# Splitting the experts' gate matrix, beside the down matrix, into one-pass products

## The chip, the cores and the metric

One core of one Trainium2 chip runs the whole program. The metric is the device time of one execution in microseconds, median of several runs. A profile of one execution shows what each engine did: PE (TensorE), DVE (VectorE), ACT (ScalarE), POOL (GpSimd) and SP (SyncE, which issues the weight loads here). Smaller is better.

## The reference, cut to what matters

The model has two layers over 512 tokens of width 1024: an attention layer and a convolution layer, each followed by a mixture of 16 experts, of which every token takes two. All is float32. The part that the change touches:

```
def moe(x, w_router, router_bias, w_gate, w_up, w_down):
    ...
    for e in range(N_EXPERTS):
        hid = jax.nn.silu(xt @ w_gate[e]) * (xt @ w_up[e])
        y = y + gates[:, e:e + 1] * (hid @ w_down[e])
    return y.reshape(b, s, d)
```

Gate and up are 1024 x 512, down is 512 x 1024. The gates are zero but for the two experts of a token, so the kernel computes each expert for its own tokens alone.

## The kernel before, in words

Every engine has its own program, written out by hand in order, and the engines meet through semaphores that count up. Sixteen experts follow each other in a fixed pattern, twice (once per layer).

For each expert a tile of up to 128 token rows is used. GpSimd gathers them from `xs` in HBM (`gather`, L1762 to L1773) into `xg`, one of two buffers; TensorE transposes them into two PSUM banks (`rows_T`, L798); ACT and DVE copy one bank each to `xgT` (L1109 and L1481), which has two buffers. `gate_up` (L810) multiplies the rows with the gate matrix into bank 0 and with the up matrix into bank 1, 8 products of 128x128 by 128x512 each, in plain float32: such a product is four passes through the array, in two instructions. ACT takes silu of bank 0 (L1115), DVE multiplies by bank 1 (`hidden`, L1488), TensorE transposes the result (`hidden_T`, L822).

`down` (L828) is done with three one-pass products (type float32r) in the place of each four-pass one: both operands are split into a high part, rounded, and a low part, the rest, and high x high, high x low and low x high are summed. ACT copies the hidden rows to `hidT_hi` and the down matrix to `down_hi` in four quarters (L1121 to L1132); DVE subtracts to get `hidT_lo` and writes the low part of the matrix over the matrix itself in the ring (L1495 to L1503). The result of down lies in banks 5 and 6. ACT copies one and DVE the other to `y_sb` (`rows_out`, L1134 and L1505), and GpSimd scatters it to `Y` in HBM (L1775 to L1786).

The order of TensorE in one turn (L857 to L862) is gate and up of expert e, transposes of the rows of e+1, down of e-1, transposes of the hidden rows of e. ACT's order (L1159 to L1163) is silu of e, row copy of e+1, y copy of e-1, hidden copy and down copies of e. DVE's (L1526 to L1530) is alike. GpSimd's order (L1798 to L1803) is gather of e+2, scatter of e, so a gather stands behind the scatter of the expert three before it.

The weights go through a ring of six slots of 2 MB (128 partitions of 16 KB). SP loads them in the order gate, up, down of each turn (L545 to L557), and a load waits until the matrix six places before it in the ring has been used.

When the run of experts ends, a check for tiles of more than 128 rows follows (`more_tiles`); it finds none for these inputs. Before the experts comes the routing on DVE, whose last steps (`rest_of_routing`, L1446) run beside the first expert.

Of the kernel before, what the change touches and what calls it, by code (L numbers as in the profile page):

```python
# [29 lines left out]
F32 = mybir.dt.float32  # L30
# [8 lines left out]
D = 1024  # L39
# [101 lines left out]
def trunk(nc, x, w_in_attn, w_out_attn, rel_bias, rpb_2d, w_pw1, b_pw1, w_dw, b_dw, conv_ln_g,  # L141
# [3 lines left out]
    with ctx:  # L145
# [56 lines left out]
        xgT = at(32, 2 * D).rearrange("p (b k n) -> p b k n", b=2, k=KD)  # L202
# [6 lines left out]
        down_hi = one_pass_at("down_hi", arena_base, 4096).rearrange("p (k n) -> p k n", k=KE)  # L209
# [77 lines left out]
        def filled(eng, c, i=None):  # L287
# [17 lines left out]
            "xt_mm": 32, "xt_cpA": 16, "xt_cpV": 16, "gu_mm": 32, "silu": 16, "hid": 16, "ht_mm": 16, "ht_cp": 16, "ht_lo": 16,  # L305
            "dn_hi": 64, "dn_lo": 64,
            "dn_mm": 32, "y_cpA": 16, "y_cpV": 16, "y_in0": 32, "y_in1": 32, "y_in2": 32, "y_in3": 32,
# [169 lines left out]
        def down_chunk(l, e):  # L477
            return MOE[l] + (47 if e == 15 else 4 + 3 * e)
# [4 lines left out]
        def reader_done(c):  # L483

            if c < NP:
                return S["proj_mm"], ITEM_END[c // 2]
            if c < NP + 2:
                return L[0]["mo_mm"], L[0].value("mo_mm", 7 + c - NP)
            if CONV <= c < CONV + 4:
                return S["pw1_mm"], (7, 8, 15, 16)[c - CONV]  # L490
            if CONV + 4 <= c < CONV + 6:
                return L[1]["mo_mm"], L[1].value("mo_mm", 7 + c - CONV - 4)
            l = 0 if c < CONV else 1
            p = c - MOE[l]

            if p < 2:
                name, v = "gu_mm", p + 1
            elif p == 47:
                name, v = "dn_mm", 32
            else:  # L500
                n, which = divmod(p - 2, 3)
                name, v = ("dn_mm", 2 * n + 2) if which == 2 else ("gu_mm", 2 * (n + 1) + which + 1)
            return L[l][name], L[l].value(name, v)
# [15 lines left out]
        def _(sp):  # L519
# [11 lines left out]
            def experts(l):  # L531
# [13 lines left out]
                with sp.Fori(0, ROUNDS) as i:  # L545
                    for u in range(2):
                        n = 2 + u
                        for which in range(3):
                            c = base + 2 + 3 * n + which

                            if which == 2:
                                m.wait(sp, "dn_mm", 2 * (n - 2) + 2, i, 4)
                            else:
                                m.wait(sp, "gu_mm", 2 * (n - 1) + which + 1, i, 4)
# [38 lines left out]
        def _(pe):  # L593
# [201 lines left out]
            def experts(l):  # L795
                m, base = L[l], MOE[l]

                def rows_T(e, i=None):  # L798
# [3 lines left out]
                    if e > 0:  # L802
                        m.wait(pe, "xt_cpA", e, i, 2)
                        m.wait(pe, "xt_cpV", e, i, 2)
# [5 lines left out]
                def gate_up(e, i=None):  # L810
                    m.wait(pe, "xt_cpA", e + 1, i, 2)
                    m.wait(pe, "xt_cpV", e + 1, i, 2)
                    if e > 0:
                        m.wait(pe, "hid", e, i, 2)
                    c = base + (3 * e - 1 if e else 0)
                    for half in range(2):
                        filled(pe, c + half, i)
                        for k in range(KD):
                            ins = mm(ps[half][:, :], xgT[:, e % 2, k, :], slot(c + half)[:, k, :], k == 0, k == KD - 1)
                        ins.then_inc(m["gu_mm"], 1)  # L820
# [7 lines left out]
                def down(e, i=None):  # L828
                    m.wait(pe, "ht_cp", e + 1, i, 2)
                    if e > 0:  # L830
                        m.wait(pe, "y_cpA", e, i, 2)
                        m.wait(pe, "y_cpV", e, i, 2)
                    m.wait(pe, "ht_lo", e + 1, i, 2)
                    w_lo = slot_part(down_chunk(l, e), KE)
                    for k in range(KE):
                        m.wait(pe, "dn_hi", KE * e + k + 1, i, 2 * KE)
                        m.wait(pe, "dn_lo", KE * e + k + 1, i, 2 * KE)
                        for half in range(2):
                            n = slice(half * 512, (half + 1) * 512)
                            terms = [(hidT_hi, down_hi), (hidT_hi, w_lo), (hidT_lo, down_hi)]  # L840
                            for a, (x_part, w_part) in enumerate(terms):
                                ins = mm(ps[5 + half][:, :], x_part[:, k, :], w_part[:, k, n],
                                         k == 0 and a == 0, k == KE - 1 and a == 2)
                            if k == KE - 1:
                                ins.then_inc(m["dn_mm"], 1)
# [26 lines left out]
            def more_tiles(l):  # L872
                m = L[l]
                m.wait(pe, "nover", 1)
                m.wait(pe, "y_cpA", NE)
                m.wait(pe, "y_cpV", NE)
                n = pe.value_load(nover_i[0:1, 0:1], min_val=0, max_val=NOVER)
                om = ometa.rearrange("p (k t c) -> p k t c", k=2, t=NT)
                with pe.If(n > 0):
                    with pe.Fori(0, n) as j:  # L880
# [10 lines left out]
                        for half in range(2):  # L891
                            m.wait(pe, "o_w", 16 * (half + 1), j, 48)
                            for k in range(KD):
                                ins = mm(ps[half][:, :], xgT[:, 0, k, :], over_w.rearrange("p (k n) -> p k n", k=KD)[:, k, :],
# [83 lines left out]
        def _(act):  # L978
# [127 lines left out]
            def experts(l):  # L1106
                m = L[l]

                def rows_copy(e, i=None):  # L1109
                    m.wait(act, "xt_mm", 2 * e + 1, i, 4)  # L1110
                    if e >= 2:
                        m.wait(act, "gu_mm", 2 * (e - 1), i, 4)
                    copy(xgT[:, e % 2, 0:4, :], ps[2][:, :].rearrange("p (k n) -> p k n", k=4)).then_inc(m["xt_cpA"], 1)

                def silu(e, i=None):  # L1115
                    m.wait(act, "gu_mm", 2 * e + 1, i, 4)
# [4 lines left out]
                def hidden_copy(e, i=None):  # L1121
                    m.wait(act, "ht_mm", e + 1, i, 2)
                    if e >= 1:
                        m.wait(act, "dn_mm", 2 * e, i, 4)
                    copy(hidT_hi, ps[4][:, :].rearrange("p (k n) -> p k n", k=KE)).then_inc(m["ht_cp"], 1)

                    c = down_chunk(l, e)
                    filled(act, c, i)
                    if e == 0:
                        m.wait(act, "idx_mm", len(STAGES))  # L1130
                    for k in range(KE):
                        copy(down_hi[:, k, :], slot(c, KE)[:, k, :]).then_inc(m["dn_hi"], 1)  # L1132
# [12 lines left out]
                rows_copy(0)  # L1145
                silu(0)
                rows_copy(1)
                hidden_copy(0)
                silu(1)
                rows_copy(2)  # L1150
                rows_out(0)
                hidden_copy(1)
                silu(2)
                rows_copy(3)
                rows_out(1)
                hidden_copy(2)

                with act.Fori(0, ROUNDS - 1) as i:
                    for e in (3, 4):  # L1159
                        silu(e, i)  # L1160
                        rows_copy(e + 1, i)
                        rows_out(e - 1, i)
                        hidden_copy(e, i)  # L1163
                for e in (13, 14):
                    silu(e)
                    rows_copy(e + 1)
                    rows_out(e - 1)
                    hidden_copy(e)
                silu(15)
                rows_out(14)  # L1170
                hidden_copy(15)
# [91 lines left out]
        def _(dve):  # L1263
# [182 lines left out]
            def rest_of_routing(l):  # L1446
                m = L[l]
                slots(l, 1)
                slots(l, 2)
# [15 lines left out]
                rows_from_slots(l, 1)  # L1465
# [12 lines left out]
            def experts(l):  # L1478
                m = L[l]

                def rows_copy(e, i=None):  # L1481
                    m.wait(dve, "xt_mm", 2 * e + 2, i, 4)
                    if e >= 2:
# [399 lines left out]
```

## Time and profile before

| what | value |
|---|---|
| median of 3 runs | 1403.93 us (1400.19 to 1405.15) |
| span of the profiled execution | 1403.2 us |
| PE busy | 1252.2 us, 89% of the span |
| DVE, ACT, POOL busy | 641.5, 377.8, 173.0 us |
| DMA | 280.65 MB moved, mean 200 GB/s |

The span runs from the first to the last instruction. A line of a timeline names its start in us from the start of the span, its duration, the engine, the line of the program, what is written and read, and in brackets how long the engine had been idle and for whom. The two expert stages lie at about 350 to 700 us and 1013 to 1368 us.

### The profile page before, as it was taken

To read this page: it belongs to the slowest core of one execution; us is meant where nothing else is said; L and a number is where in the kernel's file an instruction comes from. 1 tells how busy PE (TensorE), PEld (TensorE's weight loads), DVE (VectorE), ACT (ScalarE), POOL (GpSimd) and SP (SyncE) were. 2 spreads that over 40 slices of the span, in tenths; PEclk is the share of its full clock that TensorE was granted. 3 is DMA by queue.
4 is the path that set the end of the run, shared out by engine and by line. 5 is a ranking of instruction groups with operands and counts; after the bars stand their busy time and mean duration, and the time that the engine had idled before them with its cause. 6 is when DMAs were issued, how large, how long until landed. Compare 5 with 4: busy or idle time off the path is not lost.

```text
span 1403.2 us, 12585 instructions
## 1 busy us (share of the span) xinstructions
PE 1252.2 (89%) x4421; PEld 745.6 (53%) x4421; DVE 641.5 (46%) x1024; ACT 377.8 (27%) x603; POOL 173.0 (12%) x198
## 2 busy tenths in 40 slices
PE   6999999995999999999619999889599999999960
PEld 5799766553466556556314444335445555655540
DVE  5222145443542333334283999944444333333327
ACT  4221155312232332233142111130213223223312
POOL 3000000001010111111071000000101111111104
PEclk9999999996999999999858999989699999999985
DMA  9653410214488988999830110201459898899613
GB/s 266 218 187 120 183 58 1 90 43 175 176 323 334 335 322 333 337 339 310 296 139 30 60 60 11 110 0 53 165 184 323 319 332 321 325 340 331 252 41 156
DMA packets 60161, 280.65 MB, mean 200 GB/s; under 512 B 8593, under 2 KB 11329, under 8 KB 51748
## 3 DMA queue, kind: packets, MB, share of 16 engines
q1 hardware_dynamic: 42864, 234.89, 46.3%
q0 software_dynamic: 13696, 31.32, 6.6%
q10 hardware_dynamic: 3556, 13.87, 2.8%
q8 instruction: 26, 0.43, 0.1%
q14 instruction: 19, 0.15, 0.0%
HBM read 273.52 MB, written 28.02 MB: 215 GB/s over the span
## 4 chain that ended last, share of the span: by engine, by line
PE 74%; DVE 16%; DMA 6%; issue 2%; ACT 1%; POOL 0%; POOLq 0%; SPq 0%; ACTq 0%; DVEq 0%
PE ps L595 68%; DVE arena L1683 8%; DMA arena<-xs,arena 4%; PE ps L807 2%; PE ps L698 2%; DVE x_tok L1631 1%; PE ps L825 1%; DVE x_tok L1634 1%; DMA Y<-arena 1%; DVE mv L1623 1%; DMA arena<-Y 1%; DMA arena<-in_x_dram 1%; PE ps L604 1%; DVE stats L1347 0%; DVE stats L1348 0%
## 5 line engine op out<-in xcount | busy, mean ns | idle before, releaser
L595 PE MATMUL ps<-ring,arena 128*128 128x512 f32 x1152 | 507.8, 600 | 8.1 <-ACT arena L1248 6.5
L595 PEld LDWEIGHTS ps<-ring,arena 128*128 128x128 f32 x1152 | 219.0, 193 | 273.2 <-issue 271.6
L980 ACT ACTIVATE arena<-ps 128x512 f32<-128x512 f32 (+3 forms) x73 | 42.5, 585 | 408.2 <-PE ps L807 231.9
L1503 DVE TENSOR_TENSOR ring_part<-ring,down_hi 128x1024 fp32r<-128x1024 f32 x128 | 148.6, 1220 | 8.1 <-ACT down_hi L980 8.1
L1493 DVE TENSOR_TENSOR arena<-ps,arena 128x512 f32<-128x512 f32 x32 | 22.1, 691 | 228.1 <-issue 151.9
L980 ACT ACTIVATE down_hi<-ring 128x1024 fp32r<-128x1024 f32 x128 | 124.3, 1046 | 0.0
L1683 DVE SCALAR_TENSOR_TENSOR arena<-arena 128x512 f32<-128x512 f32 x181 | 121.1, 745 | 0.0
L595 PE MATMUL ps<-x_feat,ring 128*128 128x512 f32 x256 | 114.0, 605 | 0.3 <-issue 0.3
L595 PE MATMUL ps<-down_hi,hidT_hi 128*128 128x512 f32 x256 | 105.1, 410 | 6.0 <-DVE ring_part L1503 6.0
L595 PE MATMUL ps<-down_hi,hidT_lo 128*128 128x512 f32 x256 | 101.9, 398 | 0.0
L595 PE MATMUL ps<-ring_part,hidT_hi 128*128 128x512 f32 x256 | 101.7, 397 | 0.0
L1783 POOL DMA_INDIRECT Y<-arena x32 | 33.4, 1045 | 529.0 <-DVE arena L1509 495.2
L1509 DVE COPY arena<-ps 128x512 f32<-128x512 f32 x32 | 22.1, 690 | 153.1 <-PE ps L595 153.1
L595 PE MATMUL ps<-arena 128*128 128x4 bf16 (+5 forms) x358 | 85.6, 376 | 4.2 <-DVE arena L1437 3.9
L595 PEld LDWEIGHTS ps<-x_feat,ring 128*128 128x128 f32 x256 | 49.7, 194 | 63.0 <-issue 62.5
L595 PE MATMUL ps<-x_hi,ring_part 128*128 128x512 f32 x288 | 71.7, 403 | 3.0 <-DVE ring_part L1282 3.0
L595 PEld LDWEIGHTS ps<-x_hi,ring_part 128*128 128x128 f32 x288 | 56.2, 196 | 15.8 <-issue 3.8
L595 PEld LDWEIGHTS ps<-arena 64*128 64x128 f32 (+2 forms) x358 | 41.4, 155 | 42.9 <-issue 37.5
L595 PEld LDWEIGHTS ps<-down_hi,hidT_hi 128*128 128x128 f32 x256 | 49.3, 193 | 16.3 <-issue 6.9
L1282 DVE TENSOR_TENSOR ring_part<-ring,ring_part 128x1024 fp32r<-128x1024 f32 x24 | 29.1, 1221 | 62.5 <-ACT ring_part L980 62.4
L595 PE MATMUL ps<-ring,x_feat 128*128 128x512 f32 x128 | 55.6, 594 | 0.4 <-ACT x_feat L980 0.4
L595 PEld LDWEIGHTS ps<-down_hi,hidT_lo 128*128 128x128 f32 x256 | 49.2, 192 | 10.8
(189 smaller groups left out, 1239.8 us busy)
## 6 DMA issues: line engine op xcount, KB each, us to landing
ring<-in_w_gate_dram SPq DMA_DIRECT2D x32, 2048.0 KB, 9.4
ring<-in_w_up_dram SPq DMA_DIRECT2D x32, 2048.0 KB, 8.8
ring<-in_w_down_dram SPq DMA_DIRECT2D x32, 2048.0 KB, 9.3
ring<-in_w_pw_dram SPq DMA_DIRECT2D x6, 2048.0 KB, 10.4
ring<-in_w_in_attn_dram SPq DMA_DIRECT2D x5, 2048.0 KB, 13.7
arena<-Y ACTq DMA_DIRECT2D x16, 512.0 KB, 7.1
bias_rep<-bias_one ACTq DMA_DIRECT2D x1, 4608.0 KB, 18.0
ring<-in_w_out_attn_dram SPq DMA_DIRECT2D x2, 2048.0 KB, 11.0
```

What stands on the lines that cost most here:

```text
L595: return pe.matmul(out_, lhsT, rhs, start=first, stop=last)
L604: ins = pe.transpose(ps[6 + half][:, k * P:(k + 1) * P], x_tok[:, t, 4 * half + k::8], ident[:, :])
L698: ins = pe.transpose(ps[4 + n % 2][:, P * (b - b0):P * (b - b0 + 1)], probs[:, u % 4, P * b:P * (b + 1)], ident[:, :])
L807: ins = pe.transpose(ps[2 + half][:, k * P:(k + 1) * P], xg[:, par, 4 * half + k::8], ident[:, :])
L825: ins = pe.transpose(ps[4][:, k * P:(k + 1) * P], hid[:, k * P:(k + 1) * P], ident[:, :])
L980: return act.activation(out_, in_, ACT.Copy)
L1282: tt(lo, w, hi.bitcast(F32), ALU.subtract).then_inc(S["w_lo"], 1)
L1493: tt(hid, ps[1][:, :], sig, ALU.mult).then_inc(m["hid"], 1)
L1503: tt(slot_part(c, KE)[:, k, :], slot(c, KE)[:, k, :], down_hi[:, k, :].bitcast(F32), ALU.subtract).then_inc(m["dn_lo"], 1)
L1509: dve.tensor_copy(y_sb[:, e % 2, 512:1024], ps[6][:, :]).then_inc(m["y_cpV"], 1)
L1683: ins = stt(sums[j % 2], u[:, j:j + SEQ], taps[:, c, j:j + 1], sums[j % 2], ALU.mult, ALU.add)
L1783: pool.indirect_dma_start(out=Y[l], out_offset=bass.IndirectOffsetOnAxis(ap=curs[:, 2 + par:3 + par], axis=0), in_=y_sb[:, par, :], in_off ...
```

## The change

The gate matrix joins the down matrix: TensorE does it with three one-pass products. The up matrix keeps its four-pass products, on a plain copy of the rows. For that:

- the rows of an expert are stored three times, each in a single buffer: `x_rows` (plain), `xgT_hi` and `xgT_lo`. ACT makes the first two for both banks (four copies, `rows_high`), DVE the third (`rows_low`);
- ACT copies the gate matrix to a high buffer, in two halves of 128x2048, and DVE writes its low part over the matrix in the ring. The down matrix goes in halves too, to a buffer of its own. The gate's high buffer lies over `x_feat`, which is free during the experts;
- both halves of the y copy are ACT's, at the start of the turn two experts later (`rows_out(e - 2)`), behind `down_high` and `hidden_high` of the turn before;
- one semaphore, `w_mm`, counts halves of matrices used, in TensorE's order;
- at the start of a stage the picks, the row splits and the index rows of the routing are in another order on DVE.

TensorE's order of products and GpSimd's order are unchanged.

```diff
                 def gate_up(e, i=None):
...
+                    w_lo = slot_part(base + gate_at(e))
+                    for h in range(2):
+                        m.wait(pe, "e_lo", 2 * gate_split(e) + h + 1, i, 8)
+                        w_hi = hi_half(False, h).rearrange("p (k n) -> p k n", k=4)
+                        for k in range(4 * h, 4 * h + 4):
+                            mm(ps[0][:, :], xgT_hi[:, k, :], w_hi[:, k - 4 * h, :], k == 0, False)
+                            mm(ps[0][:, :], xgT_hi[:, k, :], w_lo[:, k, :], False, False)
+                            ins = mm(ps[0][:, :], xgT_lo[:, k, :], w_hi[:, k - 4 * h, :], False, k == KD - 1)
+                        ins.then_inc(m["w_mm"], 1)
+                    filled(pe, base + up_at(e), i)
+                    for k in range(KD):
+                        ins = mm(ps[1][:, :], x_rows[:, k, :], slot(base + up_at(e))[:, k, :], k == 0, k == KD - 1)
+                        if k % 4 == 3:
+                            ins.then_inc(m["w_mm"], 1)
...
+                def gate_high(e, i=None):
+
+                    c = base + gate_at(e)
+                    filled(act, c, i)
+                    for h in range(2):
+                        if e >= 1:
+                            m.wait(act, "w_mm", 2 * gate_at(e - 1) + h + 1, i, 12)
+                        copy(hi_half(False, h), slot(c, 1)[:, 0, HALF * h:HALF * (h + 1)]).then_inc(m["e_hi"], 1)
+
+                def down_high(e, i=None):
+
+                    c = base + down_at(e)
+                    filled(act, c, i)
...
+                    for h in range(2):
+                        if e >= 1:
+                            m.wait(act, "w_mm", 2 * down_at(e - 1) + h + 1, i, 12)
+                        copy(hi_half(True, h), slot(c, 1)[:, 0, HALF * h:HALF * (h + 1)]).then_inc(m["e_hi"], 1)
...
                 def rows_out(e, i=None):
-                    m.wait(act, "dn_mm", 2 * e + 1, i, 4)
+                    m.wait(act, "w_mm", 2 * down_at(e) + 2, i, 12)
                     if e >= 2:
                         m.wait(act, f"s_done{e % 2}", 16 * (e // 2), i, 16)
-                    copy(y_sb[:, e % 2, 0:512], ps[5][:, :]).then_inc(m["y_cpA"], 1)
...
+                    for half in range(2):
+                        copy(y_sb[:, e % 2, 512 * half:512 * (half + 1)], ps[5 + half][:, :]).then_inc(m["y_cp"], 1)
+
+                def expert(e, i=None):
+
+                    if e >= 2:
+                        rows_out(e - 2, i)
+                    gate_high(e + 1, i)
+                    silu(e, i)
+                    rows_high(e + 1, i)
+                    down_high(e, i)
+                    hidden_high(e, i)
...
             def experts(l):
...
+                def expert(e, i=None):
+
+                    gate_low(e + 1, i)
+                    hidden(e, i)
+                    rows_low(e + 1, i)
+                    down_low(e, i)
+                    hidden_low(e, i)
+
+                gate_low(0)
+                slots(l, 1)
+                rows_low(0)
+                slots(l, 2)
                 rest_of_routing(l)
+                gate_low(1)
                 hidden(0)
...
                     column(idxs, at_e, curs[:, 2 + par:3 + par])
-                    m.wait(pool, "y_cpA", e + 1, i, 2)
-                    m.wait(pool, "y_cpV", e + 1, i, 2)
+                    m.wait(pool, "y_cp", 2 * e + 2, i, 4)
                     pool.sem_inc(S["passed"], 1)
```

## Rows read from the trace of the kernel before

**Rows 1.** The page: busy time by engine, and the chain that ended last.

```profile
PE 1252.2 (89%) x4421; PEld 745.6 (53%) x4421; DVE 641.5 (46%) x1024; ACT 377.8 (27%) x603; POOL 173.0 (12%) x198
...
PE 74%; DVE 16%; DMA 6%; issue 2%; ACT 1%; POOL 0%; POOLq 0%; SPq 0%; ACTq 0%; DVEq 0%
```

**Rows 2.** Windows, layer 0 (stretch, length, busy per engine, clock, DMA share, GB/s).

```profile
558.30:578.80 20.50, 20.50 (x69) 11.83 (x69) 7.47 (x9) 6.17 (x8) 3.06 (x4) 1.00 0.91 334
...
sum 266.90, PE 266.90 PEld 154.18 DVE 96.23 ACT 80.19 POOL 40.86; mean PE 20.53 PEld 11.86 DVE 7.40 ACT 6.17 POOL 3.14
```

**Rows 3.** Windows, the same 13 periods of layer 1: their sum.

```profile
sum 269.80, PE 268.21 PEld 153.76 DVE 96.31 ACT 80.19 POOL 40.65; mean PE 20.63 PEld 11.83 DVE 7.41 ACT 6.17 POOL 3.13
```

**Rows 4.** The chain in order of time: start, duration, engine and line.

```profile
572.01 0.89 PE ps L807 x8
572.90 5.48 PE ps L595 x24
...
578.81 13.73 PE ps L595 x32
```

**Rows 5.** Timeline of one period of layer 0, engines beside PE.

```profile
578.41 0.69 DVE L1509 COPY arena<-ps 128x512 f32<-128x512 f32 x1 [4.79 <-PE ps L595]
...
578.85 0.60 ACT L980 ACTIVATE hidT_hi<-ps 128x512 fp32r<-128x512 f32 x1 [0.52 <-PE ps L825]
...
579.34 3.88 ACT L980 ACTIVATE down_hi<-ring 128x1024 fp32r<-128x1024 f32 x4
...
579.97 1.01 POOL L1783 DMA_INDIRECT Y<-arena  x1 [16.54 <-DVE arena L1509]
...
580.42 4.63 DVE L1503 TENSOR_TENSOR ring_part<-ring,down_hi 128x1024 fp32r<-128x1024 f32 x4 [0.25 <-ACT down_hi L980]
...
582.54 1.15 POOL L1770 DMA_INDIRECT arena<-xs,arena  x1 [0.85 <-POOL arena L1760]
...
585.87 0.33 SPq L556 DMA_DIRECT2D ring<-in_w_gate_dram  x1
...
592.58 0.33 SPq L556 DMA_DIRECT2D ring<-in_w_up_dram  x1
```

**Rows 6.** Line 1770, 13 gathers of 397 to 650 us: issue to landing.

```profile
DMA to landing us min/median/max: 5.9/6.4/8.2
```

**Rows 7.** The same of 1060 to 1320 us, 13 gathers.

```profile
DMA to landing us min/median/max: 6.1/9.1/11.0
```

**Rows 8.** The same of the whole span, 32 gathers.

```profile
DMA to landing us min/median/max: 4.2/6.4/11.0
```

**Rows 9.** DMA issues of 599 to 620 us (count, KB each, median us to landing).

```profile
ring<-in_w_down_dram SPq DMA_DIRECT2D x2, 2048.0 KB, 9.1
...
arena<-xs,arena POOLq DMA_INDIRECT x1, 6.4
```

**Rows 10.** DMA issues of 1099 to 1121 us.

```profile
ring<-in_w_down_dram SPq DMA_DIRECT2D x2, 2048.0 KB, 12.4
...
arena<-xs,arena POOLq DMA_INDIRECT x1, 10.0
```

**Rows 11.** Timeline of a period of layer 1 in which PE waits.

```profile
1100.70 1.02 POOL L1783 DMA_INDIRECT Y<-arena  x1 [15.48 <-DVE arena L1509]
...
1103.18 1.16 POOL L1770 DMA_INDIRECT arena<-xs,arena  x1 [0.85 <-POOL arena L1760]
...
1113.28 1.16 PE L807 MATMUL ps<-ident,arena 128*128 128x128 f32 x8
...
1119.95 0.69 DVE L1509 COPY arena<-ps 128x512 f32<-128x512 f32 x1 [4.79 <-PE ps L595]
...
1121.51 1.01 POOL L1783 DMA_INDIRECT Y<-arena  x1 [16.91 <-DVE arena L1509]
```

**Rows 12.** Timeline of the start of the expert stage in layer 0.

```profile
353.42 7.68 DVE L1437 TENSOR_TENSOR arena<-slot_bf,arena 128x3584 bf16<-128x3584 bf16 x2
353.61 15.61 PE L595 MATMUL ps<-ring,arena 128*128 128x512 f32 x32 [0.83 <-issue]
...
373.22 13.97 PE L595 MATMUL ps<-ring,arena 128*128 128x512 f32 x32
```

More of the change, by code:

```diff
@@ L494, in reader_done @@
             p = c - MOE[l]
[L496 to L503, printed above, removed]
+            return L[l]["w_mm"], L[l].value("w_mm", 2 * (p + 1))
         def load(sp, c, src, kk=KD):
@@ L549, in experts @@
                             c = base + 2 + 3 * n + which
[L551 to L554, printed above, removed]
+                            m.wait(sp, "w_mm", 2 * (c - base - SLOTS + 1), i, 12)
                             e = i * 2 + (n if which == 2 else n + 1)
@@ L810, in gate_up @@
                 def gate_up(e, i=None):
-                    m.wait(pe, "xt_cpA", e + 1, i, 2)
-                    m.wait(pe, "xt_cpV", e + 1, i, 2)
+                    m.wait(pe, "xt_lo", 2 * e + 2, i, 4)
+                    m.wait(pe, "xt_cp", 2 * e + 2, i, 4)
                     if e > 0:
                         m.wait(pe, "hid", e, i, 2)
[L815 to L820, printed above, removed]
+                    w_lo = slot_part(base + gate_at(e))
[12 more added lines that the diff above has]
+                            ins.then_inc(m["w_mm"], 1)
                 def hidden_T(e, i=None):
@@ L1144, in experts @@
                     act.activation(x_tok[:, t, :], x_tok[:, t, :], ACT.Copy, scale=ALPHA).then_inc(m["x_scaled"], 1)
-                rows_copy(0)
+                rows_high(0)
                 silu(0)
-                rows_copy(1)
-                hidden_copy(0)
-                silu(1)
[L1150 to L1168, printed above, removed]
+                gate_high(1)
+                rows_high(1)
+                hidden_high(0)
+                down_high(0)
+                gate_high(2)
+                silu(1)
+                rows_high(2)
+                down_high(1)
+                hidden_high(1)
+                with act.Fori(0, ROUNDS) as i:
+                    for e in (2, 3):
+                        expert(e, i)
+                expert(14)
+                rows_out(13)
                 silu(15)
+                down_high(15)
+                hidden_high(15)
                 rows_out(14)
-                hidden_copy(15)
                 rows_out(15)
@@ L1516, in experts @@
[L1516 to L1535 removed]
+                rows_from_slots(l, 1)
@@ L1536, in experts @@
+                rows_low(1)
+                hidden_low(0)
+                down_low(0)
+                gate_low(2)
+                hidden(1)
+                rows_low(2)
+                down_low(1)
+                hidden_low(1)
+                with dve.Fori(0, ROUNDS) as i:
+                    for e in (2, 3):
+                        expert(e, i)
+                expert(14)
                 hidden(15)
-                rows_out(14)
-                low_parts(15)
-                rows_out(15)
+                down_low(15)
@@ L1600, in more_tiles @@
                         for half in range(2):
-                            last = dve.tensor_copy(xgT[:, 0, 4 * half:4 * half + 4, :],
+                            last = dve.tensor_copy(xgT[:, 4 * half:4 * half + 4, :],
                                                    ps[2 + half][:, :].rearrange("p (k n) -> p k n", k=4))
```

159 lines of the change are left out of this document (72 added, 87 removed).

## The prediction, made before the changed kernel was run

> **What bounds the kernel now.** I read the page first: PE is busy for 89% of the span, and the chain that ended last is PE for 74% of it [rows 1]. The reader should see that PE is the place where time can be won, and then ask where in the span. The windows over the steady part of the two expert stages (gate of expert 2 to gate of expert 15, 13 periods each) show PE busy without a hole at a granted clock of 1.00, i.e. 2.4 GHz. They sum to 266.9 us in layer 0 and 269.8 us in layer 1 [rows 2, 3]. The chain gives the make-up of a period: 13.73 us of gate and up, 0.89 of row transposes, 5.48 of down, and 0.43 for the transposes of the hidden rows between 578.38 and 578.81 [rows 4]. That is 20.53 us. So 26 periods hold 536.7 us.
>
> Then I read what ran beside PE in one period, as the step that the change moves is there [rows 5]. With S = 578.65 for the first gate product of an expert: the down product before it is seen finished at 578.41 (S-0.24), when DVE takes the second half of its result; the scatter of that expert is issued at S+1.32; the gather of the rows that are transposed in this same period at S+3.89, behind the scatter on the POOL queue; the gate load at S+7.2, the up load at S+13.9. The rows are needed when up is done, at S+13.73. Landing times of the 13 gathers are 5.9 to 8.2 us (median 6.4) in layer 0, so the least slack is about 1.6 us and the usual one 3.4. In layer 1 they reach 11.0 [rows 6, 7], and PE did wait for them: in such a period the transposes began at 1113.28, right behind the gather of 1103.18 that took 10.0 us [rows 10, 11]. So a second bound lies a few us under PE: down result, copy out, scatter, gather, transposes, next down.
>
> **What the change removes on PE.** Per expert, 8 four-pass products of the gate matrix (half of the 13.73 us: 6.87) become 24 one-pass products of the shape of those in down, of which 24 take 5.48. That saves 1.39 us, and a period that PE alone bounds would be 19.14 us. Up, both transposes and down stay.
>
> **What it adds on ACT and DVE.** Per expert: two gate halves copied by ACT (128x2048 each; four 128x1024 copies take 3.88 us, so 1.94 each) and subtracted by DVE (about 4.6 us for the pair, by the down matrix now); two more ACT copies of rows; DVE subtracts both halves of the rows instead of copying one; the copy out of down goes wholly to ACT. ACT is busy 6.17 us of 20.5 now, and DVE 7.5 [rows 2]. To these come about 3.9+1.8+0.6 = 6.3 and 4.6, for 12.5 and 12 us of 19. Neither becomes the bound by its sum. The gate parts for the next expert can start when this gate is done, some 13 us before they are used, so they are hidden. If that cover were gone they would cost up to 2 us a half. Splitting rows takes four copies in place of one behind the transposes, but down (5.48) covers it.
>
> **What it moves.** This is the term that decides. Now ACT and DVE each take half of the down result at once: done at S+0.45. After the change ACT does both halves, and in its order they stand behind the second half copy of the next down matrix and the copy of the transposed hidden rows. The first of these can't start sooner: its buffer is read by the very down product that is just ending. So from the end of down (E): 1.94 + 0.5 + two copies of 0.60, overlapped a little, 1.1 = 3.55 us until y is out, where it was 0.69. What is queued behind: the scatter on POOL (0.87 us after the copy now), the gather 2.57 us behind the scatter [rows 5], and PE's next transposes wait for that. After the landing PE starts in 0.05 and needs 6.67 us to the end of the next down (1113.28 to 1119.95 [rows 11]). A loop forms:
>
> 3.55 + 0.87 + 2.57 + G + 0.05 + 6.67 = 13.7 + G, G being the landing time of a gather.
>
> The same sum with 0.72 in the place of 3.55 gives 20.9 for G = 10.0; the trace has 20.81 between scatters (1100.70 to 1121.51 [rows 11]), so the sum is good to 0.1. It beats PE's 19.14 for every G above 5.4, and no steady gather landed faster than 5.9. So PE's saving can't be had in full: the slack of 3.4 us loses 2.9 to the later copy and 1.4 to the shorter products.
>
> **Size of G.** Lower bound: 6.1, upper 11.0 [rows 6, 7]. Which of them depends on what shares the DMA engines. In a good period the down load before it had landed in about 9.1 us and the gather took 6.4; in a bad one the down load took 12.4 and the gather 10.0 [rows 9, 10]. In both the gather started 3.3 us ahead of the gate load's issue; the good ones were through by some 3 us after it, the bad ones met it. After the change the gate product ends earlier, so the gate load is issued at S+5.8 (gate done, plus 0.35), while the gather moves to E+6.99 = S+6.75. It starts 1 us behind a 2 MB load instead of 3.3 us ahead of it, and its data run beside that load all along. That is the situation of the bad periods. For it speaks less backlog: at a period of 22 us the DMA engines move 334 x 20.5/22 = 311 GB/s. I take G = 8.4, a little above the mean of the two medians (7.75), nearer to the slow layer; 22.1 us a period.
>
> The Trainium skill (DMA: Bandwidth & Descriptors, section "Queues, rings and completion order") says that an engine alternates between its queues packet by packet and drains a whole packet first. By that rule every gathered row waits for a piece of weights while a load runs, and G would stand near its upper end; the trace agrees in that gathers beside a late load took 10 us.
>
> **Experts 0, 1 and 15.** At the start of a stage the first gate must wait for the split rows: the ACT copies and DVE's subtraction end about 1.5 us later than the plain copies do now (gate at 353.61 [rows 12]), since the 3.8 us half of DVE's 7.68 us of picks stands ahead. Expert 0's saving of 1.4 pays for this; the second gate, at 373.22 now, starts about the same. Experts 1 and 15 have no late gather and keep 1.4 each: -2.8 a layer, -5.6 in all. The down matrix of the last expert is split in halves instead of quarters, 0 to 2 us later; I take 0.
>
> **Sum.** 26 x 22.1 = 574.6 against 536.7: +37.9; less 5.6: +32.3 us. The profiled span is 1403.2 us, the median of the runs 1403.9, 0.7 above: 1436 us. Bounds: G = 6.1 gives 1376, G = 11.0 gives 1504. With G = 7.16 nothing changes.
>
> **Rivals.** (1) *The gather is not slowed.* Where the engines share by bytes and the backlog goes with the longer period, G stays at the 6.3 of the good periods. The loop is then 20.0 us, the sum 26 x 20.0 = 520, -22 with the ends: 1382. For it: 14 of the 26 gathers, taken one by one, took under 6.9. Against: all of those ran ahead of the gate load. It decides at G = 7.16; below 6.87 it is measurably faster. (2) *PE's whole saving*: if the copy out were not in that order, or the gather landed within 5.4 us, 26 x 19.14 + ends gives 1358. Only gathers with no scatter ahead of them, at the start of a stage, have landed in less (4.2 at the least [rows 8]). (3) *The loads collide further*: at G near 11 the tail of the gather meets the up load at S+12.7 too, 1500. (4) *Nothing to see*, G within 0.27 of 7.16: 1397 to 1411. (5) That the gate's products don't run at the one-pass rate would need these to differ from down's, which have the same shape and types; 8 more four-pass products would leave 20.53 on PE and the loop at 22.1 just as late, since up to 1.5 us of PE would be hidden by the wait.
>
> **Chances.** Forecast (G 7.4 to 10.5, slower) 0.57; rival 3 0.03; rival 1 0.24; rival 2 0.04; rival 4 0.12. About 0.5% (7 us) is what a measurement of this kernel can tell. So slower 0.60, same 0.12, faster 0.28. The range of 8 in 10 goes from G = 6.4 (1384) to G = 10 (1478).
>
> **What would show it.** In the profile after: the y copies of ACT some 3.5 us behind the end of down; the scatter at S+4.2 and the gather at S+6.8; PE's row transposes waiting for the gather in nearly every period from expert 3 on; periods of 13.7 plus the landing time; gate in 5.5 us; ACT and DVE near 12 us a period. It is wrong if PE runs through (periods of 19.1), if gathers land in 6 us beside the gate load, or if periods are longer than the loop says because gate parts or the weight loads come late.

## The result, and the profile after

| | median | range |
|---|---|---|
| before | 1402.06 us | 1396.19 to 1405.15 |
| changed | 1520.24 us | 1506.92 to 1532.80 |

The ratio is 1.081, 95% interval [1.075, 1.088]: 118 us slower. The profiled execution, the fastest of the four, has a span of 1505.1 us, 101.9 more than the 1403.2 of before. The direction was forecast (1436), the size was not: the time lies above the range of 1384 to 1478, and above the 1504 that the sum gave for its upper bound of G, 11.0.

The page of the changed kernel, its busy time by engine, beside [rows 1]:

```profile
PE 1249.2 (83%) x4677; PEld 822.7 (55%) x4677; DVE 783.2 (52%) x1024; ACT 550.0 (37%) x731; POOL 259.0 (17%) x198
```

PE waits far more, and it lost only 3 us of busy time, where the shorter gate products should have taken off 32 times 1.39 us, i.e. 44 us. POOL's busy time rose by half though it has the same 198 instructions. Windows of the changed kernel, one per period of layer 0 (as [rows 2]: length, busy per engine, clock, DMA share, GB/s):

```profile
497.00:518.60 21.60, 19.47 (x78) 13.29 (x77) 11.90 (x10) 11.62 (x13) 6.17 (x5) 1.00 0.84 324
518.60:545.60 27.00, 21.52 (x78) 15.05 (x77) 11.85 (x9) 11.55 (x13) 6.18 (x5) 0.87 0.69 246
545.60:569.30 23.70, 20.97 (x78) 14.38 (x77) 11.78 (x9) 11.50 (x13) 6.13 (x4) 0.93 0.76 293
569.30:596.30 27.00, 22.09 (x78) 15.44 (x77) 11.93 (x10) 11.64 (x13) 6.22 (x5) 0.87 0.70 253
596.30:618.00 21.70, 19.36 (x77) 13.18 (x77) 11.80 (x9) 11.51 (x13) 6.11 (x4) 1.00 0.82 315
```

Periods of 21.6 to 27.0 us where there were 20.5. ACT and DVE are at 11.6 and 11.9 us, as worked out, and no bound. In the long periods the granted clock is 0.87, a mean of stretches at 2.4 and at 1.2 GHz; before it was 1.00. Two stretches inside the period that starts at 518.60, the first right behind a wait of 5.5 us (0.50 is 1.2 GHz):

```profile
534.00:536.00 2.00, 2.00 (x7) 1.67 (x6) 0.86 (x2) 1.80 (x4) 0.00 (x0) 0.50 0.31 131
538.00:540.00 2.00, 2.00 (x10) 1.65 (x9) 0.00 (x0) 1.39 (x1) 0.00 (x0) 1.00 0.00 0
```

Waits of PE in the changed kernel (who waited, for whom, us in total, times, longest):

```profile
PEld ps L818 <- DMA arena<-xs,arena: 135.1, 28, 9.9
...
PE ps L818 <- DMA arena<-xs,arena: 113.5, 28, 9.8
```

Both lines are one wait, seen at the weight load and at the product: PE's transposes wait for gathered rows 28 times. Two periods in the timeline of the changed kernel:

```profile
496.04 1.93 ACT L996 ACTIVATE x_hi<-ring 128x2048 fp32r<-128x2048 f32 x1
...
497.04 1.02 POOL L1817 DMA_INDIRECT Y<-arena  x1 [20.14 <-ACT arena L996]
498.01 2.29 DVE L1523 TENSOR_TENSOR ring_part<-ring,x_hi 128x2048 fp32r<-128x2048 f32 x1 [0.37 <-ACT x_hi L996]
498.07 2.27 POOL L1795 COPY arena<-arena 128x1 int32 x1
...
498.84 0.34 SPq L568 DMA_DIRECT2D ring<-in_w_gate_dram  x1
...
501.19 2.66 POOL L1805 DMA_INDIRECT arena<-xs,arena  x1 [0.85 <-POOL arena L1795]
...
507.66 1.16 PE L818 MATMUL ps<-ident,arena 128*128 128x128 f32 x8 [2.13 <-DMA arena<-xs,arena]
...
514.34 1.92 ACT L996 ACTIVATE odd_hi<-ring 128x2048 fp32r<-128x2048 f32 x1 [0.81 <-PE ps L607]
516.16 0.57 ACT L996 ACTIVATE hidT_hi<-ps 128x512 fp32r<-128x512 f32 x1
...
516.63 1.07 ACT L996 ACTIVATE arena<-ps 128x512 f32<-128x512 f32 x2
...
518.58 1.01 POOL L1817 DMA_INDIRECT Y<-arena  x1 [14.53 <-ACT arena L996]
```

```profile
522.73 2.68 POOL L1805 DMA_INDIRECT arena<-xs,arena  x1 [0.85 <-POOL arena L1795]
...
532.58 1.98 PE L818 MATMUL ps<-ident,arena 128*128 128x128 f32 x8 [5.48 <-DMA arena<-xs,arena]
...
541.34 1.92 ACT L996 ACTIVATE odd_hi<-ring 128x2048 fp32r<-128x2048 f32 x1 [0.81 <-PE ps L607]
```

The reader can walk the loop here. Down ends at 514.3, when ACT can start the second half copy (514.34); y is out at 517.70, 3.4 us later; the scatter follows at +0.88, the gather at +4.15 (522.73), its rows at +9.8 (532.5), PE's transposes at once, the end of the next down at 541.3. The gather stands 2.35 us behind the gate load (498.84 and 501.19). What [rows 5] did not have: POOL's copy of one column between scatter and gather takes 2.27 us where it took 0.7, the gather instruction itself 2.66 where it took 1.15, both beside subtractions of DVE of 2.29 us; and in the second period, after a wait of 5.5 us, transposes to end of down takes 8.76 us instead of 6.67. POOL's copy in the period of [rows 5], from the trace of before:

```profile
580.99 0.70 POOL L1760 COPY arena<-arena 128x1 int32 x1
```

Where the 101.9 us went, by the issue times of the scatters: 26 spacings (scatter 0 to 13 of both layers, each with a gather that waits for a scatter) took 536.5 us before and 636.3 after, +99.8, 24.47 us each. The starts of the two stages (first gather to first scatter) gave +5.3, their ends (scatter 13 to 15) -4.5, all else +1.3.

### The profile page after: what moved, and what is told of

Same layout as the page of the kernel before. It is cut to its first block and busy times, and to the rows that moved or that the text cites. A ratio compares the mean times of both kernels' runs of the same rounds, so it can differ in the third digit from the quotient of the medians.

```text
span 1505.1 us, 13155 instructions
## 1 busy us (share of the span) xinstructions
PE 1249.2 (83%) x4677; PEld 822.7 (55%) x4677; DVE 783.2 (52%) x1024; ACT 550.0 (37%) x731; POOL 259.0 (17%) x198
## 5 line engine op out<-in xcount | busy, mean ns | idle before, releaser
L607 PE MATMUL ps<-ring,arena 128*128 128x512 f32 x640 | 282.9, 597 | 6.5 <-ACT arena L1281 6.5
L1523 DVE TENSOR_TENSOR ring_part<-ring,odd_hi 128x2048 fp32r<-128x2048 f32 x64 | 146.5, 2292 | 120.3 <-ACT odd_hi L996 120.3
L996 ACT ACTIVATE odd_hi<-ring 128x2048 fp32r<-128x2048 f32 x64 | 122.6, 1920 | 105.3 <-PE ps L607 105.3
L1523 DVE TENSOR_TENSOR ring_part<-ring,x_hi 128x2048 fp32r<-128x2048 f32 x64 | 146.1, 2291 | 27.2 <-ACT x_hi L996 27.2
L996 ACT ACTIVATE x_hi<-ring 128x2048 fp32r<-128x2048 f32 x64 | 122.3, 1917 | 20.5 <-PE ps L607 20.5
L607 PE MATMUL ps<-odd_hi,hidT_hi 128*128 128x512 f32 x256 | 117.5, 459 | 9.1 <-DVE hidT_lo L1541 9.1
L607 PE MATMUL ps<-x_hi,xgT_hi 128*128 128x512 f32 x256 | 104.8, 409 | 8.1 <-DVE xgT_lo L1515 8.1
L607 PE MATMUL ps<-odd_hi,hidT_lo 128*128 128x512 f32 x256 | 110.6, 432 | 0.0
L607 PE MATMUL ps<-x_hi,xgT_lo 128*128 128x512 f32 x256 | 101.5, 396 | 0.0
L607 PE MATMUL ps<-ring_part,xgT_hi 128*128 128x512 f32 x256 | 101.4, 396 | 0.0
```

The costliest lines, as they stand in the source:

```text
L607: return pe.matmul(out_, lhsT, rhs, start=first, stop=last)
L996: return act.activation(out_, in_, ACT.Copy)
L1523: tt(slot_part(c, 1)[:, 0, cols], slot(c, 1)[:, 0, cols], hi_half(down, h).bitcast(F32), ALU.subtract).then_inc(m["e_lo"], 1)
```

## The experiments

Each is an edit of the changed kernel or of the one before. Ratios are to the kernel before, run on the same chip as the experiment (its median there was 1400.2 to 1402.9 us).

**1. Gathers one scatter ahead (changed kernel).**

```diff
+                gather(2, 2)
                 for e in (0, 1):
-                    gather(e + 2, e + 2)
+                    gather(e + 3, e + 3)
                     scatter(e, e)
...
-                with pool.Fori(0, ROUNDS) as i:
+                with pool.Fori(0, ROUNDS - 1) as i:
...
-                        gather(e + 2, i * 2 + (e + 2), i)
+                        gather(e + 3, i * 2 + (e + 3), i)
                         scatter(e, i * 2 + e, i)
...
+                gather(15, 15)
+                scatter(12, 12)
+                scatter(13, 13)
                 scatter(14, 14)
```

> The changed kernel with one edit on the POOL queue: each gather is issued one scatter earlier, so that it no longer stands behind the scatter of its own turn and has a whole period to land. All products, copies and weight loads stay as they are. Theory (the loop of y copy, scatter, gather and transposes is what costs the time): PE no longer waits for rows, its clock no longer falls in the expert stages, a period is bound by PE alone at 19.1 to 19.6 us, and the kernel takes 1355 to 1385 us, faster than before the change. Rival A (the extra copies and subtractions on ACT and DVE, or the weight loads, hold the products): the gather comes early and the time stays above 1450 us, with waits for ACT, DVE or ring loads in its place. Rival B (only the port of POOL and DVE): little changes here, as POOL's blocking stays; above 1450 us too.

Measured 1369.5 us, ratio 0.977 [0.973, 0.982]: 151 us less than the changed kernel by one shift on one queue. A window over the steady part of layer 0:

```profile
401.00:647.00 246.00, 246.00 (x977) 170.81 (x976) 151.46 (x103) 148.03 (x155) 75.19 (x49) 1.00 0.94 354
```

PE is busy without a hole at 2.4 GHz, with every copy, subtraction and load of the change still there. Scatters are 19.1 us apart: PE's own 19.14. The engines' sums and the loads were thus not the cause by themselves, Rival A falls. Rival B (the cause is only that POOL is held up beside DVE) falls too, as POOL's gather instruction still takes 2.65 us in most periods.

The page of this kernel also bears on the clock. It has the same 4677 products as the changed kernel, with 1204.8 us of PE busy time against 1249.2:

```profile
PE 1204.8 (88%) x4677; PEld 793.2 (58%) x4677; DVE 783.3 (57%) x1024; ACT 549.9 (40%) x731; POOL 259.6 (19%) x198
```

So in the changed kernel the same products took 44 us more of PE's time, with a mean granted clock of 0.904 against 0.929.

**2. The same shift in the kernel before.**

```diff
-                        gather(e + 2, i * 2 + (e + 2), i)
+                        gather(e + 3, i * 2 + (e + 3), i)
```

> The kernel before the change with the same edit of the POOL queue as the first of these. Theory (there the gather had slack, and PE waited for it in some periods of layer 1 only, 2.9 us in all): 2 to 6 us less than before, 1396 to 1402 us. Rival (the early gather is itself worth tens of us, whatever the products): below 1380 us.

Measured 1395.9 us, ratio 0.997 [0.995, 1.000]. The shift alone gives 4 us, the waits of layer 1. So nearly all of the 151 us is the wait that the change had made.

**3. Y copies first on ACT (changed kernel).**

```diff
                     for h in range(2):
                         if e >= 1:
                             m.wait(act, "w_mm", 2 * down_at(e - 1) + h + 1, i, 12)
+                        if e >= 1 and h == 1:
+                            rows_out(e - 1, i)
                         copy(hi_half(True, h), slot(c, 1)[:, 0, HALF * h:HALF * (h + 1)]).then_inc(m["e_hi"], 1)
...
-                    if e >= 2:
-                        rows_out(e - 2, i)
...
```

> The changed kernel with one edit on ACT's queue: the two y copies stand ahead of the second half copy of the down matrix and of the hidden copy, instead of behind them. Theory (loop): y is out 1.1 us after down instead of 3.4, so a period that waits for the gather is 2.3 us or more shorter; 26 of them give 60 us, more where the clock holds: 1410 to 1460 us, still not faster than before by more than 1%. Rival (the place of the y copies does not matter, since the landing time or the loads set the pace): within 10 us of 1520.

Measured 1490.8 us, ratio 1.065 [1.060, 1.069]: 30 us less, half of what I expected. The view of the gather's line in this kernel (13 gathers of layer 0), the same in the changed kernel, and a timeline of one period of this one:

```profile
DMA to landing us min/median/max: 9.1/9.4/10.0
```

```profile
DMA to landing us min/median/max: 6.4/8.5/9.8
```

```profile
500.76 0.34 SPq L568 DMA_DIRECT2D ring<-in_w_gate_dram  x1
500.95 2.83 POOL L1805 DMA_INDIRECT arena<-xs,arena  x1 [0.85 <-POOL arena L1795]
...
510.44 1.49 PE L818 MATMUL ps<-ident,arena 128*128 128x128 f32 x8 [2.99 <-DMA arena<-xs,arena]
```

The gather starts some 2 us earlier against the gate load and lands no earlier: 9.5 to 10.1 us after the gate load's issue in all 12 periods of layer 0 that have one, where the changed kernel has 8.8 to 12.1. The landing goes with that load, not with the gather's own start. In the two periods of the changed kernel shown above, the gate load landed 7.7 and 10.0 us after its issue and the gather 1.1 and 2.1 us behind it. Why the same load takes 7.7 us in one period and 10.0 in the next is open.

**4. Gate load held until the gather has landed (changed kernel).**

```diff
                             m.wait(sp, "w_mm", 2 * (c - base - SLOTS + 1), i, 12)
+                            if which == 0:
+                                m.wait(sp, f"g_full{n % 2}", 16 * (n // 2 + 1), i, 16)
...
+                m.wait(sp, "g_full0", 16 * 8)
```

The up and down loads stand behind the gate load on the same queue, so they are held with it.

> The changed kernel with one more wait on the queue of the loads: each gate load that would be issued beside a gather waits until that gather has landed. All else is as in the changed kernel, the late y copies too. Theory (a gather that starts after the gate load is issued gets through only when that load is done, 8.8 to 12.1 us after its issue): the gathers land 4.5 to 6 us after their own issue, a waiting period is 20 to 21.5 us, and the clock holds in most: 1390 to 1430 us. Rival (the landing time of 6.4 to 9.8 us is the gather's own, or backlog of all loads): landing times stay above 6.4 us and, with the loads later, 1510 us or more.

Measured 1428.4 us, ratio 1.019 [1.017, 1.022]: 92 us less. The same view of the gather's line in this kernel, and a window of one period:

```profile
DMA to landing us min/median/max: 5.7/5.8/9.5
```

```profile
461.00:482.00 21.00, 19.52 (x79) 13.30 (x78) 11.91 (x9) 11.56 (x12) 6.24 (x5) 1.00 0.85 325
```

With the load out of the way, and the y copies as late as in the changed kernel, the median landing falls from 8.5 to 5.8 us, the period to 21 us, and the clock stays at 1.00. The gather now comes in about 1.3 us behind the down load, the one still in flight: in one period that load is issued at 476.65 and lands at 489.45, the gather is issued at 484.91 and lands at 490.7. The 9.5 is the last gather, beside two down loads.

**5. Both of these edits.**

```diff
+                            if which == 0:
+                                m.wait(sp, f"g_full{n % 2}", 16 * (n // 2 + 1), i, 16)
...
+                        if e >= 1 and h == 1:
+                            rows_out(e - 1, i)
...
-                    if e >= 2:
-                        rows_out(e - 2, i)
...
```

> Both edits of the changed kernel: y copies ahead of the second half copy of the down matrix, and each gate load held until the gather beside it has landed. Theory: the loop is 1.1 + 0.9 + 4.1 + 5 to 6 + 6.7 = 18 to 19 us, under PE's 19.14, so nearly no wait is left: 1365 to 1390 us, where the first edit alone gave 1491. Rival (the y copies do not matter): no better than the held load alone by more than 10 us.

Measured 1411.8 us, ratio 1.007 [1.006, 1.009]: 17 us better than the held load alone, but not the 1365 to 1390 of the loop. PE still waited 1.3 us a period. One period, and the view of the gather's line (13 gathers of layer 0):

```profile
500.07 2.29 DVE L1526 TENSOR_TENSOR ring_part<-ring,odd_hi 128x2048 fp32r<-128x2048 f32 x1 [1.45 <-ACT odd_hi L999]
...
500.11 2.29 POOL L1798 COPY arena<-arena 128x1 int32 x1
...
503.26 2.82 POOL L1808 DMA_INDIRECT arena<-xs,arena  x1 [0.85 <-POOL arena L1798]
...
511.12 1.16 PE L821 MATMUL ps<-ident,arena 128*128 128x128 f32 x8 [1.27 <-DMA arena<-xs,arena]
```

```profile
DMA to landing us min/median/max: 5.9/7.8/9.1
```

The term that the expectation had too short is the landing: 7.8 us where it put 5 to 6. With it the loop is 1.1 + 0.9 + 4.1 + 7.8 + 6.7 = 20.6 us, and the periods are 20.6 us. The gather goes out 2 us sooner than in experiment 4 and still lands about a microsecond behind the down load (issued at 497.09, landed at 510.0; the gather landed at 511.1), so most of what the earlier y copies gave was lost in the landing again. The rows also show where a part of the 4.1 us between scatter and gather comes from: POOL's copy ends when DVE's instruction does, at 502.4, and takes 2.29 us.

**6. DVE's weight subtractions in pieces of 128x1024 (changed kernel).**

```diff
-                        cols = slice(HALF * h, HALF * (h + 1))
-                        tt(slot_part(c, 1)[:, 0, cols], slot(c, 1)[:, 0, cols], hi_half(down, h).bitcast(F32),
-                           ALU.subtract).then_inc(m["e_lo"], 1)
+                        for a in range(2):
+                            cols = slice(HALF * h + 1024 * a, HALF * h + 1024 * (a + 1))
+                            ins = tt(slot_part(c, 1)[:, 0, cols], slot(c, 1)[:, 0, cols],
+                                     hi_half(down, h)[:, 1024 * a:1024 * (a + 1)].bitcast(F32), ALU.subtract)
+                        ins.then_inc(m["e_lo"], 1)
```

> The changed kernel with DVE's subtractions of the gate and down matrices done in pieces of 128x1024 instead of 128x2048; the semaphores count as before. Theory (POOL's column copy and its descriptor work are held up while a DVE instruction of 2.29 us runs): POOL's copy between scatter and gather falls from 2.3 us to 0.7 to 1.3, the gather is issued 1.0 to 1.6 us sooner, and the kernel takes 1470 to 1500 us. Rival (POOL's copy is slow for another reason, or the issue time is made up for by the landing): POOL's copy stays at 2.3 us, or the time within 10 us of 1520.

Measured 1502.5 us, ratio 1.066 [1.058, 1.075]: 18 us less by the medians, just above what was expected, but the two intervals meet, and the profiled executions are level (1503.5 and 1505.1 us). So no gain in time is shown. What the trace shows is sharper: POOL's column copies, of which each period has one between scatter and gather and one behind the gather (this kernel, then the changed one; ns min/median/max):

```profile
L1797 POOL COPY arena<-arena x26: 627/736/1232, 399.3 to 693.5; 128x1 int32 x24, 128x1 int32<-128x1 int32 x2
```

```profile
L1795 POOL COPY arena<-arena x26: 199/1046/2292, 399.4 to 698.8; 128x1 int32 x24, 128x1 int32<-128x1 int32 x2
```

The longest fell from 2292 ns to 1232, the length of one shorter DVE instruction. The gather is issued 3.1 us behind the scatter instead of 4.15, but the gate load was still ahead of it, and the mean time from the gather's issue to the transposes rose from 7.95 to 9.0 us: the gain was lost again in the landing, as the second half of the rival has it.

**7. All three edits, POOL's order left alone.**

```diff
+                            if which == 0:
+                                m.wait(sp, f"g_full{n % 2}", 16 * (n // 2 + 1), i, 16)
...
+                        if e >= 1 and h == 1:
+                            rows_out(e - 1, i)
...
-                    if e >= 2:
-                        rows_out(e - 2, i)
...
-                        cols = slice(HALF * h, HALF * (h + 1))
+                        for a in range(2):
...
```

> The changed kernel with all three terms of the loop mended and the order on POOL left alone: y copies first, gate load held until the gather has landed, DVE's weight subtractions in pieces of 128x1024. With the first two the period was 20.7 us and PE still waited 1.3 us in it, since POOL's column copy took 2.3 us and its gather instruction 2.8 behind DVE. Theory (the rest of the wait is the port): POOL's two instructions together are 2.5 to 3 us shorter, PE's wait is gone, 19.2 us a period, 1365 to 1385 us, level with the kernel whose gathers are issued ahead. Rival (the rest is the weight loads, which come later when held): within 8 us of 1412.

Measured 1378.2 us, ratio 0.983 [0.978, 0.987]. The same kernel without the shorter pieces took 1411.8: beside the other two edits the pieces are worth 34 us. Periods are 19.6 us, 1.0 less: scatter to gather takes 3.1 us instead of 4.15, while the landing stays at 7.7. Added up, 1.1 + 0.9 + 3.1 + 7.7 + 6.7 is 19.5, still a little above PE's 19.14. The three terms together (late y copies, gather beside the gate load, POOL held up beside DVE) take back all but 9 us of what experiment 1 did by another way.

**8. PE kept busy ahead of the wait (changed kernel).**

```diff
+                    if e > 2:
+                        for _ in range(3):
+                            mm(ps[7][:, :], ident[:, :], x_tok[:, 0, 0:512])
                     m.wait(pe, f"g_full{par}", 16 * (e // 2 + 1), i, 16)
```

> The changed kernel with three float32 products of 128x512 (0.86 us each, 2.6 in all) of constant data into an unused PSUM bank, ahead of each wait of TensorE for the gathered rows, from expert 3 on. They add work and no result that is read. Theory (part of the loss is the clock, which is granted at 1.2 GHz for 6.8 us after waits of 2 to 5 us, over the down products): the granted clock stays at 2.4 GHz in the expert stages, the long periods lose about 2 us, the short ones gain at most 0.6: 1485 to 1505 us. Rival (the clock costs nothing, as the loop hides it): 1520 to 1540 us.

Measured 1505.2 us, ratio 1.067 [1.062, 1.071]: 15 us less, with 2.6 us of work added per expert. Windows of this kernel, in stretches of 24 us:

```profile
430.00:454.00 24.00, 18.88 (x63) 12.47 (x62) 6.75 (x6) 6.83 (x9) 2.88 (x3) 0.86 0.52 193
454.00:478.00 24.00, 23.97 (x92) 16.00 (x91) 13.82 (x9) 13.54 (x16) 6.14 (x4) 1.00 0.82 317
478.00:502.00 24.00, 20.89 (x72) 13.56 (x71) 9.62 (x8) 8.90 (x9) 6.17 (x4) 0.93 0.67 245
502.00:526.00 24.00, 22.27 (x85) 14.61 (x84) 12.00 (x9) 11.85 (x13) 6.16 (x4) 1.00 0.77 287
```

The clock is at 1.00 in more of them, but not in all: where the rows came 3 to 5 us after the added products it fell again. The medians and their intervals are apart, but the profiled executions are level (1506.8 and 1505.1 us), and the trace shows why: transposes to end of down falls from 8.1 to 7.2 us on average, while the time from the gather's issue to the transposes rises from 7.95 to 8.75. Why the rows came later there is open. So this edit does not price the clock in time; that the clock is a part of the loss stands on the 44 us of PE busy time in experiment 1 and on the longer term in the loop. Of the seven such windows from 430 to 598 us this kernel has four at 1.00, two at 0.93 and one at 0.86; the changed kernel has one, two and four.

**9. Late y copies in the kernel before.**

```diff
                     for k in range(KE):
+                        if k == 2 and e >= 1:
+                            rows_out(e - 1, i)
                         copy(down_hi[:, k, :], slot(c, KE)[:, k, :]).then_inc(m["dn_hi"], 1)
...
-                    m.wait(act, "dn_mm", 2 * e + 1, i, 4)
+                    m.wait(act, "dn_mm", 2 * e + 2, i, 4)
...
                     copy(y_sb[:, e % 2, 0:512], ps[5][:, :]).then_inc(m["y_cpA"], 1)
+                    copy(y_sb[:, e % 2, 512:1024], ps[6][:, :]).then_inc(m["y_cpV"], 1)
...
```

(DVE's `rows_out` and ACT's other calls of it are dropped, and ACT now waits for both halves of down before the first copy.)

> The kernel before the change with one edit: ACT does both y copies, behind the hidden copy and two of the four quarter copies of the down matrix. The gate stays in four-pass products and nothing is split that was not. Theory (the late copy moves the gather beside the gate load): y is out 4 us after down instead of 0.7, the gather is issued as the gate load is, lands 9 to 12 us later, PE waits 2.4 us or more in each period and loses clock: 1455 to 1510 us. Rival (splitting the gate causes the loss): 1400 to 1420 us.

Measured 1475.9 us, ratio 1.049 [1.044, 1.054]. Nothing of the gate is split here, PE's work is that of before, and 73 us are lost. Timeline of one period:

```profile
446.75 1.16 POOL L1763 DMA_INDIRECT arena<-xs,arena  x1 [0.85 <-POOL arena L1753]
...
447.19 0.34 SPq L556 DMA_DIRECT2D ring<-in_w_gate_dram  x1
...
455.75 1.60 PE L807 MATMUL ps<-ident,arena 128*128 128x128 f32 x8 [1.87 <-DMA arena<-xs,arena]
```

The gather goes out 0.4 us ahead of the gate load, with POOL not held up (1.16 us), and lands 9.0 us later, where [rows 5] and [rows 6] have it 3.3 us ahead and landed in 6.4. Moving the y copies is enough to fall out of that gap.

**10. Gathers ahead and the shorter pieces (changed kernel).**

```diff
-                        cols = slice(HALF * h, HALF * (h + 1))
+                        for a in range(2):
...
-                        gather(e + 2, i * 2 + (e + 2), i)
+                        gather(e + 3, i * 2 + (e + 3), i)
...
```

> The changed kernel with the gathers one scatter ahead and DVE's weight subtractions in pieces of 128x1024. Theory (in the steady part the port costs nothing there, as the gather has a period of slack; at the start of a stage the first gathers are still held up behind DVE's split of the first gate matrix): 2 to 6 us less than the 1369.5 us of the gathers ahead alone. Rival (more and shorter DVE instructions cost as much as they free): 1368 to 1375 us.

Measured 1364.4 us, ratio 0.973 [0.968, 0.977]: the fastest, 5 us less than experiment 1 by the medians, and 5.6 by the profiled spans. The trace has the gain where the theory put it: the scatters are 19.1 us apart in both, and the time up to the first scatter of a stage is 2.5 us shorter in layer 0 and 2.7 in layer 1. The gate split is worth its cost once the gather is off the path: 1364.4 against the 1395.9 of the kernel before with the same shift.

## Why the prediction was right and where it failed

*Bounds, and the two changed sums.* PE's 19.14 us a period was right: experiment 1 has 19.1. ACT and DVE came to 11.6 and 11.9 us against 12.5 and 12.

*The moved copy.* "3.55 us until y is out": 3.4. The copy to scatter term of 0.87: 0.88. That the slack would be used up and a loop of y copy, scatter, gather, transposes and down would take over was right, and experiments 1, 4 and 9 show it from three sides. The wait for the gather came in all 26 periods.

*The landing time.* G = 8.4 forecast; in layer 0 the 13 gathers took 6.4 to 9.8, mean 7.9. The reason given, a gather behind the gate load, was right, and experiment 4 shows it. It stood 2.3 us behind that load, where the prediction had 1. The rule of the Trainium skill (DMA: Bandwidth & Descriptors, "Queues, rings and completion order") pointed the same way: gather and loads lie on different queues of the same engines and take turns by packets. The runs agree in the direction, since the gather takes longer beside a load. They don't show turns packet by packet; what they show is a gather that lands some 1 to 3 us behind the load issued before it: the gate load in the changed kernel, the down load in experiments 4 and 5.

*The step that failed* is the sum of the loop, "13.7 + G", where two of its durations were taken over from the rows of before though the change alters them:

- "the gather 2.57 us behind the scatter" was 4.15. I listed DVE's halves of 128x2048 and gave them no price on POOL. POOL's copy stood beside a 2.29 us piece of DVE and ended with it: 1.6 us more a period. With pieces half as long it was 3.1 (experiment 6). The sign was in the trace of before, where POOL's copy and gather instruction took 0.70 and 1.15 us beside pieces of 1.2 us, against 0.20 and 1.01 at their shortest.
- "6.67 us to the end of the next down" was taken at the full clock, which held through [rows 11] where PE had waited 0.9 us. In the changed kernel it took 6.7 us in 9 of the 26 periods, after waits of 2.0 to 2.6 us, and 8.1 to 9.5 us in the other 17, after waits of 2.3 to 6.7 us, with the clock at 1.2 GHz in a part of it. Its mean is 8.1 us, 1.4 more than forecast.

The means of the 26 periods are 3.4 + 0.9 + 4.1 + 7.95 + 8.1, i.e. 24.5 us instead of the 22.1 that I used (which had G too high by 0.5). Over 26 periods that is 62 us, which is most of the miss of 70 in the profile (101.9 against 32.3).

*Starts and ends of the stages.* "-5.6 in all" was wrong as well, the starts and ends gave +0.8. The ends alone gave -4.5. The starts gave +5.3, nearly all of it the late y copy of expert 0: 3.4 us from the end of down to y, where it was 0.7, once in each stage. In layer 0 the first gate also began at 355.89 instead of 353.61, more than the 1.5 us allowed: the first gather's instruction took 2.18 us beside DVE instead of 1.09, and its rows landed after 5.4 us instead of 4.2.

*Rivals.* Rival 1 (the gather is not slowed) fell with the landing times, and experiment 4 shows that the load was the cause. Rival 2 (PE's whole saving) was the state of experiment 1, not of the change. Rival 3, at 1500 with a chance of 0.03, was the nearest, by another mechanism: not G near 11, but POOL held up beside DVE, and the clock. The remaining gap between the profiled 1505 and the median 1520 is open; no other execution has a trace.

## What to carry to other kernels

When an engine is relieved, write down the loop that lies just under it, with every instruction and every queue in it, and ask of each duration whether the change alters it: a longer instruction on one engine can lengthen its neighbour's, and a wait can lower the clock of the work behind it. A small gather that is issued just before a big load and one that is issued just behind it are two different things. If such a gather can be issued a turn earlier, do that first; here it turned a loss of 8% into a gain of 2.3%, and of 2.7% with the shorter pieces.

## What the runs showed of the hardware that was not expected

- A gather of up to 128 rows of 4 KB, issued 0.1 to 2.5 us behind a 2 MB load, landed 8.8 to 12.1 us after that load's issue in layer 0 of the changed kernel (up to 13.3 in layer 1), and 9.5 to 10.1 in experiment 3, where it went out 2 us earlier. With the gate load held it landed 5.8 us after its own issue (experiment 4), and 7.8 where it was issued 2 us nearer to the down load (experiment 5).
- POOL's copy of a 128x1 column took 2.29 us beside a DVE instruction of 128x2048 on float32 (experiment 5) and at most 1.23 us beside ones of 128x1024 (experiment 6). POOL's gather instruction took 2.66 us beside the longer ones and 1.15 beside the shorter.
- After the longer waits for rows in the changed kernel, TensorE's clock was granted at 1.2 GHz in a part of the down products (0.87 over a period of 27 us, with a wait of 5.5). It stayed at 2.4 GHz in a period with a wait of 2.1 us there, and in the period shown of experiment 4, with waits of about 1.5.
